# Turning the normed query and key heads of a hybrid decoder layer by transposing DMAs

## The diff under test

The product `qbs[q]` is turned by a transposing DMA, issued from SyncE and written straight into `QKTs` or `QmT`, in place of four TensorE transposes into a bank of PSUM and a VectorE copy out of it. Each of the two buffers has a semaphore of its own, raised when the DMA has landed; what waited for the transposes or for the copy waits for that. In the planner the step `QTc` stands 6.4 us after the projection in place of 7.6 us plus the transposes and 0.3 us, and takes no bank. SyncE issues these DMAs in its one order, with the loads of x and the stores of turned outputs.

```diff
         def gained():
             self.put("hnv", n, b, q, prev)
             self.give(b, "tmp", n)
-        def turned():
-            b2, was2 = self.take()
-            self.pe(4 * T128, "qT", n, b2, was2, q)
-            def copied():
-                self.put("QTc", n, b2)
-                self.give(b2, "QT", n)
-            self.later(0.3, copied)
...
-        self.later(7.6, turned, True)
+        self.slot_of[n] = q
+        self.later(6.4, lambda: self.put("QTc", n, q))
...
+        def landed(n):
+            return of("QT%d" % plan.slot_of[n], n)
...
-                elif kind == "qT":                              # TensorE
-                    n, bk, was, q = a
-                    pe.wait_ge(*of("qb", n))
-                    if was:
-                        pe.wait_ge(*of(*was))
-                    turn(qbs[q], bk, 4).then_inc(*up("qT", n))
...
                         if u == 0:
-                            pe.wait_ge(*of("QT", 64 + 4 * tg + 3))
+                            for n in range(4):
+                                pe.wait_ge(*landed(64 + 4 * tg + n))
...
                     if s == 0:
-                        pe.wait_ge(*of("QT", 16 * hp + 2 * g + 1))
+                        pe.wait_ge(*landed(16 * hp + 2 * g))
+                        pe.wait_ge(*landed(16 * hp + 2 * g + 1))
...
                     if prev is not None:                        # VectorE, hn3
-                        dve.wait_ge(*of("qT", prev))
+                        dve.wait_ge(*landed(prev))
...
-                elif kind == "QTc":                             # VectorE
-                    dve.wait_ge(*of("qT", n))
...
-                    dve.tensor_copy(dst, bankb(bk)[:, 0:512].rearrange("p (j t) -> p j t", j=4)).then_inc(*up("QT", n))
...
                 elif kind == "wo29":                            # GpSimd
-                    pool.wait_ge(*of("qT", 63))
+                    pool.wait_ge(*landed(62))
+                    pool.wait_ge(*landed(63))
...
+                elif kind == "QTc":                             # SyncE
+                    n, q = a
+                    hp, t = n // 16, n % 16
+                    sp.wait_ge(*of("qb", n))
+                    if hp in (2, 3) and t == 0:
+                        sp.wait_ge(*of("sc", last_of[hp - 2]))
+                    if hp == 4:
+                        if t % 4 == 0:
+                            sp.wait_ge(*of("sc", unit_step[t // 4 - 2, 7]) if t > 4 else of("mv", (1, 1)))
+                        dst = QmT[:, t // 4 % 2, :, tsl(t % 4)]
+                    else:
+                        dst = QKTs[hp % 2][:, :, tsl(t)]
+                    sp.dma_start_transpose(out=dst, in_=qbs[q]).then_inc(*up("QT%d" % q, n, 16))
```

More of the change, by code:

```diff
@@ L94, in __init__ @@
         self.conv_from = None
+        self.slot_of = {}
         self.held, self.phase = set(), 0
@@ L1286, in vector_program @@
                     if prev is not None:
-                        dve.wait_ge(*of("qT", prev))
+                        dve.wait_ge(*landed(prev))
                     dve.tensor_tensor(out=groups(qbs[q], ng), in0=groups(tmps[q], ng),
                                       in1=st8s[q][:, 8:8 + ng].unsqueeze(2).to_broadcast([128, ng, nd]), op=ALU.mult).then_inc(*up("qb", n))
-                elif kind == "QTc":
-                    n, bk = a
-                    hp, t = n // 16, n % 16
-                    dve.wait_ge(*of("qT", n))
[L1294 to L1301, removed]
-                    dve.tensor_copy(dst, bankb(bk)[:, 0:512].rearrange("p (j t) -> p j t", j=4)).then_inc(*up("QT", n))
                 elif kind == "ones":
```

## The program it belongs to

```python
D_MODEL, BATCH, SEQ, MEM_LEN = 2048, 8, 2048, 256
DIFF_HEADS, DIFF_HALF, DIFF_VDIM = 8, 64, 128     # two softmax maps of 64 per head
MEM_HEADS, MEM_HEAD_DIM, FFN_HIDDEN = 4, 128, 5632

h = rmsnorm(x, g_mix)
u, c_gate, b_gate, q, k, v, q_m = split(h @ w_in)            # 3 x 512, 3 x 1024, 512 columns
y_conv = rmsnorm(b_gate * causal_conv3(c_gate * u), g_conv_out)
q = apply_partial_rope(rmsnorm(q, g_q), cos, sin)            # per head of 64: norm, then rotary on 16
k = apply_partial_rope(rmsnorm(k, g_k), cos, sin)
p = softmax(causal(q @ k.T * 64 ** -0.5))                    # (head, map, query, key)
y_diff = rmsnorm((p[map 0] - lam * p[map 1]) @ v, g_sub) * 0.8
k_m, v_m = split(rmsnorm(mem, g_mem) @ w_mem_kv)
y_mem = rmsnorm(softmax(rmsnorm(q_m) @ rmsnorm(k_m).T * 128 ** -0.5) @ v_m, g_mem_out)
x = x + concat(y_conv, y_diff, y_mem) @ w_o
hf = rmsnorm(x, g_ffn)
return x + (silu(hf @ w_gate) * (hf @ w_up)) @ w_down
```

## The kernel as it stood

| | before |
|---|---|
| time, median of 3 | 2973.63 us (2973.55 to 3370.07) |
| profiled execution, its own time | 2972.63 us |
| its span, slowest core | 2971.1 us (others from 2963.1 us) |
| TensorE busy | 2833.7 us (95%) |
| VectorE busy | 1434.2 us (48%) |
| ScalarE busy | 699.2 us (24%) |
| GpSimd busy | 266.0 us (9%) |
| DMA | 284.78 MB, mean 96 GB/s |

### Profiler output for the unedited kernel

How to read it: one execution, slowest core, us unless ns; L and a number is a source line. 1 busy time by engine, 2 the same in 40 slices (tenths; PEclk the granted TensorE clock), 3 DMA queues, 4 the chain that set the end, 5 groups by cost and what they waited for, 6 DMA issues and landing times.

```text
span 2971.1 us, 46497 instructions; the slowest of 8 cores (2963.1 to 2971.1 us)
## 1 busy us (share of the span) xinstructions
PE 2833.7 (95%) x16564; PEld 1395.7 (47%) x16564; DVE 1434.2 (48%) x2604; ACT 699.2 (24%) x1207; POOL 266.0 (9%) x482
## 2 busy tenths in 40 slices
PE   4999998899999799999999999999999999999999
PEld 2656555545544344444444444444444444444444
DVE  4854556455454434376666663200366666650000
ACT  3555565544434411111111110000011111110000
POOL 2421111101100011100000000000000000000000
PEclk9999999999999699999999999999999999999999
DMA  6433200311241654534444446666544444445665
GB/s 180 128 76 65 47 14 12 61 39 23 49 82 24 149 167 149 180 90 88 88 86 85 86 85 151 152 130 131 107 88 88 88 87 87 85 88 109 130 130 126
DMA packets 84846, 284.78 MB, mean 96 GB/s; under 512 B 23696, under 2 KB 38032, under 8 KB 57744
## 3 DMA queue, kind: packets, MB, share of 16 engines
q0 software_dynamic: 24192, 171.98, 32.7%
q1 hardware_dynamic: 60432, 109.83, 11.3%
HBM read 408.66 MB, written 45.09 MB: 153 GB/s over the span
## 4 chain that ended last, share of the span: by engine, by line
PE 86%; DVE 5%; issue 3%; ACT 3%; DMA 2%; POOL 0%; DVEq 0%; ACTq 0%; SPq 0%; POOLq 0%
PE ps L1006 35%; PE ps L1027 20%; PE ps L950 7%; PE ps L793 6%; PE ps L885 5%; PE ps L869 4%; PE ps L840 3%; PE ps L804 2%; PE ps L763 2%; DVE arena L1288 1%; ACT arena L1046 1%; DMA arena<-pos 1%; ACT arena L1086 1%; DMA arena<-wmix 1%; DVE arena L1429 0%
## 5 line engine op out<-in xcount | busy, mean ns | idle before, releaser
L1006 PE MATMUL ps<-arena 128*128 128x512 bf16 x4928 | 1072.8, 379 | 11.4 <-ACT arena L1177 4.8
L1006 PEld LDWEIGHTS ps<-arena 128*128 128x128 bf16 x4928 | 479.6, 98 | 603.9 <-issue 34.5
L1027 PE MATMUL ps<-arena 128*128 128x512 bf16 x2816 | 608.1, 379 | 0.0
L1429 DVE TENSOR_TENSOR arena<-arena,ps 128x512 f32<-128x512 f32 x528 | 362.1, 686 | 347.8 <-PE ps L1006 315.8
L1027 PEld LDWEIGHTS ps<-arena 128*128 128x128 bf16 x2816 | 275.5, 98 | 332.2
L1429 DVE TENSOR_TENSOR arena<-arena 128x1024 bf16<-128x1024 bf16 (+2 forms) x538 | 361.6, 719 | 69.8 <-DMA arena<-wgu 65.1
L1086 ACT ACTIVATE arena<-ps 128x1024 bf16<-128x1024 f32 (+1 forms) x288 | 280.9, 975 | 332.7 <-PE ps L840 330.4
L1429 DVE TENSOR_TENSOR arena<-ps,arena 128x512 bf16<-128x512 f32 (+1 forms) x152 | 104.3, 686 | 485.7 <-PE ps L1027 483.7
L793 PE MATMUL ps<-arena 128*128 128x512 bf16 x1280 | 312.0, 383 | 0.9 <-DMA arena<-wmix 0.9
L1177 ACT ACTIVATE arena<-ps 128x512 f32<-128x512 f32 x88 | 52.2, 593 | 803.3 <-PE ps L1006 803.3
L950 PE MATMUL ps<-arena 128*128 128x512 bf16 x1024 | 225.5, 381 | 1.7 <-DVE arena L1417 1.7
(11 more groups left out here) (115 smaller groups left out, 1519.7 us busy)
## 6 DMA issues: line engine op xcount, KB each, us to landing
arena<-wgu POOLq DMA_DIRECT2D x88, 1024.0 KB, 7.9
arena<-wd POOLq DMA_DIRECT2D x40, 1024.0 KB, 11.0
arena<-x SPq DMA_DIRECT2D x32, 1024.0 KB, 5.9
arena<-wmix POOLq DMA_DIRECT2D x32, 1024.0 KB, 14.6
run<-arena SPq DMA_DIRECT2D x16, 1024.0 KB, 4.2
arena<-run SPq DMA_DIRECT2D x64, 256.0 KB, 12.3
out<-arena SPq DMA_DIRECT2D x64, 256.0 KB, 17.0
mix<-arena SPq DMA_DIRECT2D x40, 128.0 KB, 1.8
```

The lines of the kernel that those rows point to most:

```text
L1006: ins = pe.matmul(bank(b0 + bk), lhsT=lhs[:, kc, :], rhs=rhs[:, kc, :], start=(first and kc == 0), stop=(last and kc == 7), skip_group_che ...
L1027: ins = pe.matmul(bank(i), lhsT=places[ch][:, tsl(i)], rhs=w[:, c, :], start=(ch == 0), stop=(ch == NHC - 1))
L1429: dve.tensor_tensor(out=dst, in0=a, in1=b, op=op).then_inc(*up(name, key))
```

## A guess before measuring

TensorE was taken as nearly the limit from about 20 to 800 us, so shortening its stream should pass almost whole. The terms 20.8 + 2 + 5 - 4, about 24 us, gave 2950 us, range 2934 to 2977 us.

## On the chip

The kernel now needs 0.58% less time.

| | before | after |
|---|---|---|
| time, median | 2976.39 us (6 runs) | 2959.05 us (6 runs, from 2955.34) |
| ratio to before, 95% interval | | 0.9942 [0.9927, 0.9957] |
| profiled execution, its span | 2971.1 us | 2959.1 us |
| spans of its eight cores | 2963.1 to 2971.1 us | 2935.9 to 2959.1 us |
| TensorE busy, instructions | 2833.7 us, 16564 | 2813.9 us, 16244 |

The change gains 0.58%, about 17 us. The medians of the table count all executions; the ratios and ranges from here on leave out those in which the four cores of a die ran at a lower clock and took longer.

A forecast was written before the change was run, and what follows sets the result against it.

The forecast's parts named there:

- TensorE's stream: From about 20 to 800 us: 80 heads of four transposes, 0.26 us each, leave TensorE, 20.8 us, passing almost whole.
- 2 us for masks: VectorE loses 80 copies; TensorE waits 29.2 us for its masks in 29 waits, of which 2 us come back.
- 4 us for scores that wait for a turned head: Scores of each first memory unit and of the first tiles may wait a few us for transposing DMAs, 4 us lost.
- a loop of 7.0 us a tile opens to 6.3 us: First stage: without four transposes needing VectorE's product, TensorE sets the pace; 0.7 us over some 11 tiles, 5 us more.
- a buffer is needed again only two heads later: Product buffers between VectorE and the DMAs: needed again after at least 10 us, so VectorE seldom waits.
- a turned head lands in 3 to 6 us: Each of 80 DMAs of 128 KB: a plain one lands in 1.8 us, a turned one estimated at 3 to 6 us.
- The crowding of the loads: Transposing DMAs over 10 us or crowding x and weights delay masks: 80 heads lose about 1 us, 3040 us; slower 0.09.

## Looking back

### Why the prediction was right in its time, and which of its steps were wrong

The prediction forecast 2950 us (2934 to 2977), a gain of 24 us; 2959 us were measured, and a gain of 17 us. Moving the turns off TensorE pays as forecast and somewhat more: four of the eight cores end 29 us earlier. The shortfall is a stop of TensorE late in the first stage, on one core of each pair. Those held cores start their scores 16 us after the others and end only 13 us earlier than before the change, and the slowest core sets the time. The sum did not have this stop. That the time still fell into the range is in part luck: the range reached up to the time of before, the gain elsewhere was larger than forecast, and three terms of the sum missed in ways that cancel.

**TensorE's stream, forecast: 80 times 0.26 us, 20.8 us.** TensorE's busy time fell from 2833.7 to 2813.9 us, by 19.8 us. In the attention stretch the forecast was 64 times 0.26, 16.6 us, plus 2 us for masks, less 4 us for scores that wait for a turned head. From the first scores to the output projection the eight cores took 880.0 us before and 865.1 us after on average: 14.9 us against a sum of 14.6. The terms are not all right for that. The 2 us from masks did not come: on the slowest core TensorE's waits for VectorE's masks were 35.1 us before and are 34.8 us after, although VectorE lost 80 copies and the 71.0 us in which it stood before them. The 4 us of waiting did not come either: in that stretch only two cores waited for a turned head, 1.0 and 0.3 us. And TensorE's waits for ScalarE's exponentials before the scores, for which the sum had nothing, rose from 10.8 to 14.3 us on the slowest core.

**The first stage, forecast: a loop of 7.0 us a tile opens to 6.3 us, with the transposes 9 us in all.** Right, and too small. A tile takes 6.09 us (3.45, 1.75 and 0.89 us for the three kinds of matmul on the chain), and the four cores that were not held start their scores at 142.0 us on average in place of 155.0: 13.0 us. The estimate had taken 0.065 us for a transpose and 0.115 for a product of 256 columns; the chain gives 0.056 and 0.109. It had also counted 11 tiles, where 13.0 us are 14 times 0.91 us.

**The step that failed: a buffer is needed again only two heads later, at least 10 us, and a turned head lands in 3 to 6 us, so VectorE seldom waits.** The buffer's part was right: on the slowest core VectorE needed it 12 us after the issue. The landing was sized without load. Half of the turned heads land in 2.4 us, those of the first stage beside the rows of x in 5 to 7 us, but beside two 1 MB loads of weights one took 28.1 us. VectorE stood 16.3 us before its product, and in its one order everything behind stood too; TensorE idled 13.8 us and then came back at a granted clock of 0.50. The four held cores start their scores at 158.0 us on average, 16.0 us later than the others and 3.0 us later than before the change. The crowding of the loads had been named as the way to a slower kernel, but for all 80 heads and at 3040 us (80 heads at 1 us add up to about 3054); it happened in one place.

**What the runs show of the cause.** The main cause is the late landing of turned heads beside the weight loads of the first stage: up to 28.1 us, against 12 us of slack.

- With only the first 16 heads turned by DMA the kernel was 0.2% slower (ratio 1.0020 [1.0000, 1.0041]), one core of each pair 14 to 23 us behind the other. With only heads 16 to 79 turned so, it gained 13 us (0.9956 [0.9936, 0.9975]) with no such split. So the first stage holds the stop.
- With the DMAs of the first 16 heads cut from 128 KB to 4 KB, and not turned, at the same pace and with the same waits, the stop was gone on all cores (scores from 140.3 to 143.9 us) and the time 2947.9 to 2952.7 us. So it is the heads' DMAs beside the loads, not the pace.
- With plain copies of the full 128 KB, not turned, TensorE's stop was 3.2 and 3.3 us on the two held cores that ran the stage at full clock, against 7.7 to 13.8 us with turned heads, and their heads landed within 19.9 us. So the traffic makes the smaller part of the stop, and turning on the way the larger. The time hardly shows it (ratio 0.9948 [0.9924, 0.9973], against 0.9942 for the change).
- The trace tells the two parts apart. On each held core of the kernels that turn the first heads by DMA and keep the loads where they were, and on no other core of them, 12 to 17 packets of 8 KB, of the weights and of the rows of x, took over 4 us each, up to 15.2 us, all begun between 111 and 123 us; the median of a weight packet is 0.62 us. Before the change, with plain copies and with 4 KB copies none took over 2.8 us. Where the longest took 6.7 us, TensorE stopped 7.7 us; where it took 15.1 us, 13.8 us.
- With the two weight loads moved behind the last rows of x the stop moved with them (10.0 us on one core). With four buffers in place of two, the wait for the turned head became one of 10.6 us for a row of x. With both, every core started its scores by 142.9 us. So the stop is a matter of slack too: two buffers of products and three of rows do not cover turned heads that land in up to 22.7 to 28.1 us.

**What stays open.** Taking the stop away gave 5 to 9 us of the 16: the kernels without it ran at about 2948 to 2951 us. In the changed kernel the attention stretch takes 865.1 us on average, but 867.6 with the 4 KB copies, 868.9 with the first 16 heads on TensorE and 870.7 with four buffers and later loads, all three kernels in which the two cores of a pair enter it together. One wait makes up most of that: in these three TensorE stands for the turned memory queries on every core, 2.9, 3.4 and 3.7 us on average, and in the changed kernel on two cores, at most 1.0 us. That it comes from the cores of a pair being in step is likely, and was not tried. Nor is it shown where the kernel with plain copies loses what it saves in the first stage.

Why the packets stand so long is not shown, nor why on one core of a pair: turned heads beside weight loads are not enough, since after 160 us, with 64 heads still to turn, no packet of 8 KB takes over 4 us until 1050 us, in any of the kernels. The Trainium skill's "HBM Reference", Specifications (TRN2), says that two cores share one HBM domain and its bandwidth of about 716 GB/s. That the loser changes by pairs agrees, but on the held core only 31 to 55 GB/s moved from 114 to 126 us, far less than the 210 GB/s of the 6 us behind them, so bandwidth alone is not the whole of it. The Trainium skill's "DMA: Bandwidth & Descriptors", Queues, rings and completion order, says that each DMA engine takes turns between its queues packet by packet. That heads of over 500 small packets, turned or not, wait behind long packets of weights agrees with the 17 to 20 us of the latest landing on the cores that were not held and with plain copies. It does not explain single packets of 7 to 15 us.

### What to carry to other kernels

Before moving work from a busy engine to DMAs, size the landing at the worst place of the timeline, beside the largest loads, and count the buffers for that: here the median was 2.4 us and the worst 28.1 us, and the late landings put four cores 16 us behind the other four. Look at every core, since the slowest sets the time: the change gained 29 us on four cores and 13 us on the other four. When a wait is taken away by more buffers, ask which wait comes next: here it was the rows of x, from the same crowded stretch. And when two kernels end at the same time, look at the stage itself before calling them alike: the plain copies ran as long as the change, with a quarter to a half of its stop.

### What the runs showed of the hardware

- A DMA from SBUF to SBUF that turns 128 x 512 bf16 took 2.4 us to land by the median, and SyncE 1.175 us to issue; a plain one of the same 128 KB landed in 2.3 us at best and took 0.605 us to issue, and the issue of a 1 MB load of x takes 0.33 us. The Trainium skill's "Advanced Engine Details and Errata", X-Bar Transpose (TRN2), calls transposing DMAs as fast as regular ones. By these numbers that holds within 0.1 us of landing, and not for the issue. Each turning DMA made 544 packets under 512 bytes (43520 more on the page, for 80).
- Beside 1 MB loads of weights that difference grew: turned heads landed up to 28.1 us after their issue, on cores with packets of 8 KB that took up to 15.2 us; plain copies of the same size landed within 20.5 us, with no packet of 8 KB over 2.6 us.
- Two cores of a pair that run the same program do not share a crowded stretch evenly: in each of four executions of the changed kernel one core of every pair got through and the other ended 11.6 to 20.4 us behind.
- After some 14 us of idling TensorE came back at a granted clock of 0.50, and its first 16 matmuls took 5.14 us in place of 3.45: 1.7 us more on top of the idle time.
